# Two merge-gate blocks computed inside the recurrence, the r tiles in its fill, and side weights loaded in the front

## The diff under test

- **Front.** The four r tiles leave its end. In their place the first two side weights are loaded into the front's raw buffers, which are now kept (`keep.side`).
- **Fill of the recurrence.** Side work begins with the four r tiles (written to `sum_ps`, copied out by ScalarE in one instruction), then the gate and the q latent; its weights rotate through four buffers instead of three.
- **Last steps of the recurrence.** Merge-gate blocks 0 and 1 are computed as 16 products (8 for each), placed one at a time between the other pieces at v = 11 to 14. Their weights come in 16 loads of 256 KB, into columns of the keys and values that earlier steps have read. The value weights and the next block's weights are also loaded in pieces.
- **Settle.** It has four merge-gate blocks instead of six; the rope loads wait for `y_sum`; the one block behind the values is now the fourth.
- **Orders.** The pieces of all engines' loops over `v` in the recurrence are put in another order, and the loops begin at other values of `v`.

```diff
-    raw = sb("in_raw", [P, RAWS, D])
+    raw = keep.side
...
-            for m in range(PAIRS):
-                if m < 2:
-                    sp.wait_ge(w_lo_done, WIDES + m - RAWS + 1)
-                elif m == 2:
-
-                    sp.wait_ge(kk_mm, len(PIECES))
-                else:
-
-                    sp.wait_ge(lo_free, 1)
-                sp.dma_start(late[m], io["w_in"][T_R + m]).then_inc(late_landed[m], 16)
+            for n in range(RAWS):
+                sp.wait_ge(w_lo_done, WIDES + n - RAWS + 1)
+                sp.dma_start(raw[:, n, :], side_weights(io, n)).then_inc(side_land, 16)
...
-            for m, t in enumerate(R_UNITS):
-                pe.wait_ge(late_landed[m], 16)
-                pe.wait_ge(drained, t - 1)
-                for k in range(KD):
-                    last = nc.tensor.matmul(in_ps[t % 2][:, 0:OWN], late[m][:, k * P:(k + 1) * P], keep.h_own[:, k, 1:OWN + 1],
-                                            start=k == 0, stop=k == KD - 1)
-                last.then_inc(used, 1)
-
...
+SIDE = [*(("r", i) for i in range(PAIRS)), *(("gate", (k + KD // 2) % KD) for k in range(KD)), *(("ql", k) for k in range(KQ))]
+
+
+def side_weights(io, n):
+    kind, i = SIDE[n]
+    return io["wg"][i] if kind == "gate" else io["w_in"][(T_QL if kind == "ql" else T_R) + i]
...
-    SIDE = [("gate", k) for k in range(KD)] + [("ql", k) for k in range(KQ)]
-    side_w = [sb("side_w", [P, D])] + [flat(seen_all[:, b]) for b in range(2)]
+    side_w = [keep.side[:, b] for b in range(2)] + [flat(seen_all[:, b]) for b in range(2)]
+    KEPT_SIDE = 2
...
+    held = [[KD - 1, *range(KD - 1)], [*range(1, KD), 0]]
+    freed = [[3, *range(PASSED + 1, EMIT + 1)], [*(min(PASSED + i + 2, EMIT) for i in range(1, KD)), STEPS]]
+    piece = lambda b, k: rk[:, (T_K, T_V)[b]:(T_K, T_V)[b] + PAIRS, OWN + held[b][k] * P:OWN + (held[b][k] + 1) * P]
+    loads_upto = lambda n: len([k for k in range(KEPT_SIDE, n + 1) if k % len(side_w) == n % len(side_w)])
...
+                if i < 4:
+                    wait(pe, "r", 1)
...
+        def merged(self, n):
+
+            pe = self.eng
+            b, k = divmod(n, KD)
+            wait(pe, "vals", 2 * STEPS)
+            pe.wait_ge(merged_in[b], 16 * KD)
+            wait(pe, "merged", b)
+            nc.tensor.matmul(aside[1][:].rearrange("p c u t -> p (c u t)").rearrange("p (u t) -> p u t", t=P),
+                             keep.h_own[:, k, 1:OWN + 1], piece(b, k), start=k == 0, stop=k == KD - 1).then_inc(S["merged_mm"], 1)
...
+        def readers(self):
+            act = self.eng
+            wait(act, "side_mm", PAIRS)
+            nc.scalar.activation(keep.r[:], sum_ps[:].rearrange("p c u t -> p (c u t)").rearrange("p (u t) -> p u t", t=P),
+                                 ACT.Copy).then_inc(S["r"], 1)
...
+        def merged(self, b):
+            act = self.eng
+            wait(act, "merged_mm", KD * (b + 1))
+            nc.scalar.activation(keep.gate_first[:, b, :], aside[1][:].rearrange("p c u t -> p (c u t)"), ACT.Tanh,
+                                 scale=0.5).then_inc(S["merged"], 1)
...
-            for n, (kind, i) in enumerate(SIDE):
-                if n >= len(side_w):
-
-                    sp.wait_ge(S["side_mm"], n - len(side_w) + 1)
-                src = io["wg"][i] if kind == "gate" else io["w_in"][T_QL + i]
-                sp.dma_start(side_w[n % len(side_w)][:], src).then_inc(side_in[n % len(side_w)], 16)
-
-            sp.wait_ge(S["added"], EMIT)
-            sp.dma_start(keep.gate_raw, gate_weights(io, 0)).then_inc(S["gate_in"], 16)
+            for n in range(KEPT_SIDE, len(SIDE)):
+                wait(sp, "side_mm", n - len(side_w) + 1)
+                sp.dma_start(side_w[n % len(side_w)], side_weights(io, n)).then_inc(side_in[n % len(side_w)], 16)
+            for k in range(KD):
+                for b, done in enumerate(("added", "vals_mm")):
+                    wait(sp, done, freed[b][k])
+                    sp.dma_start(piece(b, k), io["w_merge"][b][:, k].rearrange("p (u t) -> p u t", t=P)).then_inc(merged_in[b], 16)
             wait(sp, "gates_mm", EMIT)
-            sp.dma_start(keep.uv, io["uv"]).then_inc(S["uv_in"], 16)
-            sp.wait_ge(S["gate_in"], 16)
-            sp.wait_ge(S["uv_in"], 16)
+            for k in range(KKV):
+                wait(sp, "solve_mm", 2 * (EMIT - 2) + k)
+                sp.dma_start(keep.uv[:, k], io["uv"][:, k]).then_inc(S["uv_in"], 16)
+            wait(sp, "merged_mm", KD)
+            for k in range(KD // 2):
+                sp.dma_start(keep.gate_raw[:, k], gate_weights(io, EARLY)[:, k]).then_inc(S["gate_in"], 16)
...
-            for v in range(-3, STEPS + 2):
+            for v in range(-8, STEPS + 2):
+                if v == 0:
+                    t.side(11)
+                if v == 14:
+                    t.merged(13)
...
+                if v == 12:
+                    t.merged(4)
+                if v == -2:
+                    t.side(1)
...
+                if v == 13:
+                    t.merged(9)
...
+                if v == 11:
+                    t.merged(0)
...
+                if v == -8:
+                    t.side(0)
...
-            for v in range(-6, STEPS):
+            for v in range(-7, STEPS + 2):
...
+                if v == 9:
+                    t.merged(0)
...
-            for v in range(-4, STEPS):
+            for v in range(-3, STEPS + 1):
...
-    uv, raw = keep.uv, [keep.gate_raw, sb("gate_raw", [P, KD // 2, 2, MERGED_HALF])[:]]
+    late_half = sb("gate_raw", [P, KD // 4, 2, MERGED_HALF])
+    uv, raw = keep.uv, [[keep.gate_raw[:, 0:KD // 4], keep.gate_raw[:, KD // 4:]],
+                        [keep.side[:].rearrange("p t (two n) -> p t two n", two=2), late_half[:]]]
...
+                for half in range(2):
+                    sp.dma_start(raw[n % RAWS][half], gate_weights(io, EARLY + n)[:, half * KD // 4:(half + 1) * KD // 4]).then_inc(
+                        gate_in[n % RAWS], 16)
...
+            sp.wait_ge(y_sum, 1)
...
-            for n in range(4, len(MERGED)):
-                sp.wait_ge(gate_mm, n - RAWS + 1)
-                load_gate(n)
...
             gates(2)
-            gates(3)
             pe.wait_ge(kvn_done, KKV)
...
-            for n in range(4, len(MERGED)):
-                gates(n)
+            gates(3)
...
+        keep.side = sb("side", [P, 2, D])
+        keep.gate_first = sb("gate_first", [P, EARLY, MERGED_HALF])
```

More of the change, by code:

```diff
@@ L44 @@
 STEPS = len(STREAMS)
+EARLY = 2
 BACK_END, PASSED, EMIT = 2, 4, STEPS - 2
@@ L492, in chosen @@
                     link(nc.vector.scalar_tensor_tensor(forward, backward, cols_of(keep, "ways", 2 * i + 1), forward, ALU.mult, ALU.add))
-            for n in range(FULL + PAIRS):
+            for n in range(FULL):
                 drain(n)
@@ L752, in side @@
             else:
[L753 to L754 removed]
+                if kind == "ql":
+                    wait(pe, "clear", 1)
+                bank = ql_ps if kind == "ql" else sum_ps
+                out = bank[:].rearrange("p c u t -> p (c u t)")[:, i * P:(i + 1) * P]
                 for k in range(KD):
@@ L1318, in _ @@
                 if v == -1:
-                    t.side(5)
+                    t.side(7)
+                if v == 14:
+                    t.merged(14)
+                if v == 13:
+                    t.merged(9)
+                if on(v - 1):
+                    t.corner(v - 1)
+                if v == -2:
+                    t.side(2)
+                if v == 12:
+                    t.merged(5)
+                if v == 0:
+                    t.side(13)
+                if on(v):
+                    t.carried(v, 2)
@@ L1320, in _ @@
+                if v == 11:
+                    t.merged(0)
+                if on(v - 1):
+                    t.full(v - 1)
+                if v == 12:
+                    t.merged(6)
                 if on(v - 1):
                     t.from_state(v - 1, 0)
-                    t.full(v - 1)
                 if v == 0:
-                    t.side(9)
-                if on(v):
-                    t.carried(v, 2)
+                    t.side(14)
+                if on(v + 3):
+                    t.gates(v + 3)
@@ L1333, in _ @@
[L1333 to L1340, removed]
+                    t.from_values(v - 1, 1)
+                if v == 13:
+                    t.merged(11)
+                if on(v):
+                    t.carried(v, 3)
+                if v == -1:
+                    t.side(8)
+                if v == -2:
+                    t.side(4)
@@ L1341, in _ @@
                 if on(v - 1):
                     t.ends(v - 1, 0)
-                if v == -1:
-                    t.side(7)
+                if v == -2:
+                    t.side(5)
+                if on(v + 1):
+                    t.tokens(v + 1)
+                if v == 11:
+                    t.merged(2)
+                if v == 13:
+                    t.merged(12)
```

(87 more changed lines are left out.)

152 lines of the change are left out of this document (58 added, 94 removed).

## The program it belongs to

```python
(q_lat, kv_lat, kr, g_mla, ..., r, k, v, wd_f, wd_b, ad_f, ad_b, g_rwkv, gl) = project_in(x, mod_x, g_pre, w_in)
...
def step(S, inp):                     # wkv_scan: over tokens, forwards and backwards
    r_t, w_t, k_t, v_t, kk_t, a_t = inp
    s_kk = jnp.einsum('bhvk,bhk->bhv', S, kk_t)
    S = S * w_t[:, :, None, :] - s_kk[..., None] * (kk_t * a_t)[:, :, None, :] + v_t[..., None] * k_t[:, :, None, :]
    y = jnp.einsum('bhvk,bhk->bhv', S, r_t) if emit else None
...
s_mla, s_conv, s_rwkv = jnp.split(jax.nn.sigmoid(gate_logits), 3, axis=-1)      # gate_logits: 3 x 1024 columns of h @ w_in
merged = s_mla * br_mla + s_conv * br_conv + s_rwkv * br_rwkv
return h_res + ada_gate * rms_norm(merged @ p['w_out'], p['g_post'])
```

## Baseline

| what | value |
|---|---|
| time, median of 3 runs | 764.86 us (759.59 to 770.82) |
| profiled execution | 766.53 us, span 764.8 us on its slowest core; spans of the cores 744.0 to 764.8 us |
| TensorE matmul (PE) busy | 700.0 us, 92% |
| VectorE (DVE) / ScalarE (ACT) / GpSimd (POOL) busy | 384.6 / 274.9 / 109.5 us |
| phases of this core | front 0 to 247 us, recurrence to about 505 us, settle to about 591 us, attention and merge to the end |
| mean granted TensorE clock of the core | 0.911 |

### Profiler output for the unedited kernel

One profiled execution on the slowest core, in us unless ns is written; L12 is line 12 of the kernel. 1 busy time (PEld: TensorE's weight loads), 2 busy tenths in 40 slices (PEclk: granted clock), 3 DMA queues, 4 the chain that ended last, 5 costly groups with the idle time before them and its releaser, 6 DMA issues. The chain is left out here.

```text
span 764.8 us, 20059 instructions; the slowest of 8 cores (744.0 to 764.8 us)
## 1 busy us (share of the span) xinstructions
PE 700.0 (92%) x8680; PEld 553.3 (72%) x8680; DVE 384.6 (50%) x642; ACT 274.9 (36%) x582; POOL 109.5 (14%) x187
## 2 busy tenths in 40 slices
PE   3699999999999799999997999979799999899995
PEld 3467687777888599999997899854343577699742
DVE  3766332777411688999997854325400233333131
ACT  5633102222200567777774622332121354300001
POOL 1000223323110523222212100030050000000000
PEclk9779999999999599999997955779789999989998
DMA  8960410110021830010004000043990900069330
GB/s 266 339 234 2 124 37 27 43 42 27 28 80 31 249 113 18 19 31 18 18 18 141 4 3 2 3 180 111 220 339 1 375 11 0 1 197 373 124 160 27
DMA packets 18587, 77.14 MB, mean 101 GB/s; under 512 B 2082, under 2 KB 2466, under 8 KB 16196
## 3 DMA queue, kind: packets, MB, share of 16 engines
q1 hardware_dynamic: 16580, 71.51, 28.6%
q10 hardware_dynamic: 1920, 4.36, 1.8%
HBM read 73.86 MB, written 2.00 MB: 99 GB/s over the span
## 5 line engine op out<-in xcount | busy, mean ns | idle before, releaser
L298 PE MATMUL front_banks<-h_hi,in_hi 128*128 128x512 f32 (+1 forms) x288 | 74.7, 368 | 1.8 <-ACT h_hi L572 1.2
L298 PE MATMUL front_banks<-h_hi,in_lo 128*128 128x512 f32 (+1 forms) x288 | 73.0, 362 | 0.0
L298 PE MATMUL front_banks<-h_lo,in_hi 128*128 128x512 f32 (+1 forms) x288 | 71.3, 360 | 0.0
L298 PEld LDWEIGHTS front_banks<-h_hi,in_hi 128*128 128x128 f32 x288 | 48.9, 192 | 13.4 <-ACT h_hi L572 3.3
L298 PEld LDWEIGHTS front_banks<-h_hi,in_lo 128*128 128x128 f32 x288 | 48.8, 192 | 8.6
L298 PEld LDWEIGHTS front_banks<-h_lo,in_hi 128*128 128x128 f32 x288 | 47.9, 189 | 8.6 <-issue 0.4
L1172 DVE COPY_PREDICATED joint<-m_level,turned 128x512 f32<-128x512 uint8 x65 | 48.7, 749 | 2.2
L453 DVE COPY rk<-front_banks 128x1280 f32<-128x1280 f32 x10 | 14.9, 1492 | 67.9 <-PE front_banks L298 67.9
L854 PE MATMUL low_ps<-carry,joint 64*64 64x32 f32 x1248 | 48.8, 232 | 0.2 <-ACT carry L1036 0.2
L515 POOL TENSOR_TENSOR in_lo<-in_raw,in_hi 128x1024 fp32r<-128x1024 f32 x10 | 23.9, 2389 | 169.0 <-ACT in_hi L561 169.0
L854 PEld LDWEIGHTS low_ps<-carry,joint 64*64 64x64 f32 x1248 | 45.0, 150 | 2.1 <-issue 0.3
(11 more groups left out here) (298 smaller groups left out, 1314.8 us busy)
## 6 DMA issues: line engine op xcount, KB each, us to landing
rk<-w_in_dram SPq DMA_DIRECT2D x22, 512.0 KB, 5.7
in_raw<-w_in_dram SPq DMA_DIRECT2D x14, 512.0 KB, 3.7
rk<-w_merge_dram SPq DMA_DIRECT2D x3, 2048.0 KB, 10.0
gate_raw<-w_merge_dram SPq DMA_DIRECT2D x3, 2048.0 KB, 12.8
br_w<-w_merge_dram SPq DMA_DIRECT2D x6, 1024.0 KB, 13.2
x_in<-x_dram SPq DMA_DIRECT2D x10, 512.0 KB, 10.8
kk<-wm_dram SPq DMA_DIRECT2D x4, 1024.0 KB, 12.6
po_w<-w_out_dram SPq DMA_DIRECT2D x1, 4096.0 KB, 14.0
```

The costliest lines, as they stand in the source:

```text
L298: last = nc.tensor.matmul(in_ps[unit_of(j) % 2][:, a:e], w[:, j % 2, k * P:(k + 1) * P], h[:, k, a:e], start=start, stop=stop)
```

## Forecast, written ahead of the run

TensorE was taken to bound the kernel almost everywhere the change acts. The sum was 764.9 - 28.5 (settle and front) + 4.5 (fill) + 14 (last steps) - 2 (smaller loads) = 753 us, with a range of 739 to 767 us.

## Measured

The kernel now needs 1.3% less time.

Over 18 runs the changed kernel took 755.0 us (749.9 to 789.3) beside 772.5 us for the kernel before in its own 18 runs on the same chip; the ratio of the two is 0.9874 (95% interval 0.9839 to 0.9909). That is 1.3% faster, 9.7 us of the 772.5 (1 - 0.9874, times 772.5). The ratio compares undisturbed runs only, so it is not the quotient of the two medians, which lie 17.5 us apart. The later experiments ran on faster chips, on which the kernel before took 755.6 to 759.5 us, so ratios and phases are compared there, not times across chips.

What follows compares the result with a forecast made beforehand.

Steps and rivals of the forecast that it cites:

- the likeliest outcome, within 2%: Whole kernel: time within 2% of before, chance 0.57; faster by over 2% had 0.36, slower by over 2% 0.07.
- the moved work, booked at 10 us: Settle and front together lose 28.5 us; r products add 4.5 us in the fill, sixteen products 14 us in last steps.
- Two of six blocks out of settle, 21 us off: Settle: two gate blocks fewer take about 16.5 us off TensorE, and the 4.4 us weight wait goes too: 21 us.
- r tiles, 7.5 us off and 4.5 us back: Front loses 7.5 us of r tiles; their 7.8 us of products add 4.5 us in the fill, with 7.3 us idle.
- Sixteen products, 14 us added, priced with nine of them at half clock: Last recurrence steps: two blocks, 14.2 us at full clock, taken as 18 us; about 4 fall into idle time, 14 added.
- With loads of 256 KB I count 2 us back: Stretch where the 2 MB load lands: 4.0 us of idle TensorE, of which smaller loads give 2 us back.
- The new orders I take as neutral: Recurrence loops: the new orders could not be priced from rows and were taken as neutral.
- The other side of the forecast: Recurrence: products in the last steps' serial chain and new orders add 1.5 us for each of 13 steps, 20 us: 772 us.

## Looking back

### Why the forecast came near the time and its sum did not hold

**The main cause.** The kernel is faster mostly because the 2 MB load of merge-gate weights no longer lands in the middle of the recurrence, which the forecast put at 2 us. The new orders, which it put at nothing, shorten the recurrence's end; step lengths show this, times alone do not. The recurrence runs 13 steps of 128 tokens; all step lengths here are means of eight cores in one profile. While that load landed in the kernel before, in step 8, TensorE stood still for 1.6 to 4.4 us, and with this its granted clock fell to 0.50 for 6.8 to 10.2 us. Steps 8 and 9 took 36.8 us in the kernel before, and 30.4 to 30.6 us in five profiles of kernels that load these weights late. Steps 10 to 12 took 46.5, 50.8 and 51.7 us in three profiles with the old orders, and 43.1 to 44.2 us in four with the new orders and all six merge-gate blocks in settle.

Times agree as far as they reach. With both moves undone (merge-gate blocks back in settle, r tiles back in the front) and all else kept, the kernel took 749.0 us, beside 748.7 us for the change itself and 759.5 us for the kernel before; an earlier set of runs gave it a ratio of 0.9889 (0.9844 to 0.9934). With the old 2 MB load put back as well, it was at 1.001 (0.9944 to 1.0076): the load's new time is needed. The kernel before with only its loads made late was at 0.9915 (0.9863 to 0.9967), about 6.5 us. That the new orders have a part is read from the steps: from the first to the twelfth they took 187.4 and 188.6 us with the late loads alone, 189.4 us before, and 179.1 to 180.2 us with late loads and new orders. The ratios do not part these kernels, as their intervals overlap, and with the new orders and the old load the steps took 184.3 us while the ratio was 1.001. So the part of the orders in the time is not shown. The time is that of the slowest of eight cores: in the profile before, that core took 203.4 us for the 12 steps and lost 29.0 us to the clock in steps 8 to 12; with both moves undone the longest took 186.6 and 185.4 us.

**The time.** 753 us was forecast, 11.9 us less; measured were 755.0 us and a ratio of 0.9874, 9.7 us less. The range and the likeliest outcome, within 2%, held. But the runs leave little or nothing of the time to the moved work, booked at 10 us, and nearly all of it to the load and the orders, booked at 2 us and at nothing. That these errors cancelled was luck.

**Two of six blocks out of settle, 21 us off: right.** Settle lost 18.9 us, 86.6 to 67.7, and that row already holds 2.0 us of products that now run behind the last y. The 4.4 us wait for weights is gone.

**r tiles, 7.5 us off and 4.5 us back: near in size.** The change needs 55.0 us from the last front product to the first solve, and the kernel with the moves undone 57.4 us: 2.4 us, where 3 were forecast. Putting the r tiles back alone left the ratio at 0.9856 (0.9761 to 0.9951), so no gain of this size can be seen in the time.

**Sixteen products, 14 us added, priced with nine of them at half clock: near in size.** On cores at full clock, the kernel without these products and the one with them differ by 11.9 us: 9.9 us from step 10 to the last y and 2.0 us behind it. The slow stretch that the forecast priced them in was the clock's fall in the kernel before, and not a trait of these steps.

**"With loads of 256 KB I count 2 us back": the first step that failed.** The forecast took the 2 MB load at its idle time alone, 4.0 us in one stretch of 20 us, and let half of it return. It did not ask what the clock did behind the hole, and it gave the pieces no price. Two larger sums stand in its place. Without the 2 MB load steps 8 and 9 are 6.3 us shorter (36.8 to some 30.5 us), more of it through the clock (4.9 us) than through idle time. The sixteen loads of 256 KB cost 5.7 us in steps 4 to 9: 96.2 to 97.6 us in four profiles with them, 90.8 to 91.7 us in five with neither them nor the 2 MB load. In the changed kernel the two nearly cancel, 97.9 us before and 96.2 and 97.4 us after.

**"The new orders I take as neutral": the second that failed.** In steps 1 to 7 it is so (106.1 us before; 105.9 and 104.7 us with the new orders and the moves undone). In steps 10 to 12 it is not: with the late loads in both, 50.8 and 51.7 us in the old orders, 43.5 and 44.1 us in the new ones. It is the clock: 10.1 and 11.0 us lost to it in these three steps against 1.6 and 2.7 us, with nearly the same idle time (4.2 and 4.7 us against 4.5 and 4.0 us).

**The other side of the forecast.** A step longer by 1.5 us each through the new orders did not come: with the moves undone no step of 1 to 7 is longer than before by more than 0.6 us.

**Why the sum came out nevertheless.** The forecast had the moves at about 10 us and the rest at 2. Beside each other on one chip, the moves gained 18.5 us in settle (82.3 to 63.8) and 2.4 us at the r tiles, and gave back 14.8 us up to the last y (187.8 to 202.6). That leaves 6 us on the mean core, none on the slowest, and nothing that the times (748.7 and 749.0 us) can tell. Of the 14.8 us the clock took 7.5, and 5.3 of these fell on two neighbouring cores that ran at a granted clock of 0.81 from 275 to 412 us, for which nothing in the change is known to be the cause. The rest of the change, forecast at 2 us, gave 8.4 and 14.4 us by the two ratios with the moves undone (0.9889 and 0.9810).

**Open.** How much the moves are worth, between nothing and some 6 us. Why short waits bring the clock down on some cores and not on others in one execution. What in the new orders does it: step 10 was over 20 us on 12 of 24 cores in three profiles with the old orders and on 11 of 64 in eight with the new ones, but on 4 of 8 with the products left out and their loads kept, and a single wait of 0.48 us stood ahead of two of these falls. What differs clearly is how far a fall reaches: step 11 took 22.6 us on 6 of the 24 cores with the old orders and 19.1 us at most on the 64. The side weights loaded early stood in every kernel with the new orders and were not tried alone.

### What to carry to other kernels

Before a moved piece of work is priced, look at the granted clock of the stretch it leaves and the one it enters: here a hole of 3 us under a big load had some 10 us at half clock behind it, which cost another 5 us, more than the hole itself. Put large loads where TensorE has nothing urgent, and treat loads cut into pieces as a cost that is spread, not removed (5.7 us here). When TensorE stands still and the profile names no wait, look whether the packets of the "instruction" queues kept coming. And when a change bundles moves with a new order and new load times, undo the moves and keep the rest: that one kernel showed where the gain was not.

### What the runs showed of the hardware

- Two waits of 0.65 and 0.48 us within 2 us preceded a fall of the granted clock from full to 0.50 that lasted 47.8 us, with PE busy in nearly all of it; on other cores of the same execution the same waits had no such effect (step 10 at 17.2 us instead of 24.3). A single wait of 0.48 us stood ahead of falls of 20.5 us on two cores of another kernel.
- While a load of 2 MB landed (309 GB/s in one 5 us stretch), TensorE's stream had a hole of 1.6 to 4.4 us on every core that no semaphore explains, and 1.1 to 2.1 us with the new orders. The packets of instruction queue q8, 4.1 us apart otherwise, came 6.5 to 9.3 us apart there, and TensorE went on 1.3 to 1.6 us after the late one had landed. Without a load in that stretch (both moves undone, late loads) the hole is not there. Cut in pieces of 256 KB, the holes come more often, most of them shorter, and again all 14 holes over 0.9 us between 340 and 425 us end 1.3 to 1.6 us after such a packet; 3.2 us is the longest on the slowest core of the change, 1.8 us busy in 5 us at a DMA share of 0.83:

```profile
415.00:420.00 5.00, 1.82 (x77) 1.64 (x75) 3.74 (x9) 0.96 (x2) 0.68 (x2) 1.00 0.83 214
420.00:425.00 5.00, 5.00 (x109) 4.71 (x102) 3.31 (x6) 2.22 (x6) 1.29 (x3) 0.58 0.04 10
```

- Code that was not changed took 170 us on six cores and 184 and 187 us on two in one execution, by the clock alone; a single profile's phases are not good to more than a few microseconds. The two were neighbours, cores 0 and 1. Cores 4 and 5 of the same execution ran at 0.81 over the same stretch of the recurrence; the first line is core 4, the second core 5:

```profile
280.00:410.00 130.00, 129.84 (x3693) 122.37 (x3692) 111.97 (x212) 87.49 (x233) 32.15 (x49) 0.81 0.14 38
280.00:410.00 130.00, 130.00 (x3668) 122.80 (x3664) 111.61 (x211) 87.43 (x232) 32.13 (x49) 0.81 0.14 38
```
